# Loading and splitting the second chunk of the per-layer gate early, with products of ones in the norm

## The edit

The second chunk of `w_ple_gate` (columns 256 to 511) no longer goes through `raw`. It is loaded in sixteen pieces of 128 x 128 behind the loads of eight pairs of gate and up chunks, into `gw_raw`, which shares its memory with `gw_lo`. ScalarE and VectorE split it in one instruction each beside the second group of the down projection. The first chunk now goes through its ordinary slot; in `two_chunks` the aside pair serves u = 1. The remaining gate chunks and all chunks behind them have a number one lower, so they use the other slot. The splits that stood before and inside the norm are gone; those of the third gate chunk stand behind tiles 3 and 5. TensorE issues ten 128 x 128 products of ones into bank 7 after the sums of squares.

```diff
--- before.py
+++ after.py
@@ -57,7 +57,7 @@
 
 
 STAGES = [("qkv_in", 3, 3), ("conv_in", 4, 4), ("q", 2, 4), ("kv", 1, 3), ("ple_w", 1, 0), ("mix_out", 4, 4), ("ple", 0, 4),
-          ("gate_up", 22, 22), ("down", 12, 4), ("ple_gate", 4, 4), ("even_dqk", 4, 4), ("even_v0", 2, 2),
+          ("gate_up", 22, 22), ("down", 12, 4), ("ple_gate", 3, 4), ("even_dqk", 4, 4), ("even_v0", 2, 2),
           ("even_fqk", 4, 4), ("even_v1", 2, 2),
           ("even_out", 4, 4), ("ffn_up0", 16, 16), ("ffn_down0", 16, 4), ("ret_qk", 8, 8), ("ret_v", 8, 8),
           ("ret_g", 8, 8), ("ret_out", 8, 4), ("ffn_up1", 16, 16), ("ffn_down1", 16, 4)]
@@ -68,7 +68,7 @@
 for _name, _nc, _np in STAGES:
     C0[_name], P0[_name], E0[_name], PER[_name] = len(CHUNK_END), _p, _e, max(1, _nc // max(1, _np))
     _n = max(_nc, _np) if _np else 0
-    CHUNK_END += [_e + (_n * (j + 1)) // _nc if _name != "kv" else _e + _n for j in range(_nc)]
+    CHUNK_END += [_e + _n if _name == "kv" else _e + (1, 3, 4)[j] if _name == "ple_gate" else _e + (_n * (j + 1)) // _nc for j in range(_nc)]
     _p, _e = _p + _np, _e + _n
 C0["ple"] = C0["ple_w"]
 CHUNKS = len(CHUNK_END)
@@ -154,7 +154,7 @@
     return isinstance(i, int) and i == 0
 
 
-BY_TURNS = {c for name, n in (("qkv_in", 2), ("conv_in", 4), ("mix_out", 4), ("gate_up", 22), ("down", 12), ("ple_gate", 4), ("ret_g", 8),
+BY_TURNS = {c for name, n in (("qkv_in", 2), ("conv_in", 4), ("mix_out", 4), ("gate_up", 22), ("down", 12), ("ple_gate", 3), ("ret_g", 8),
                               ("ret_out", 8)) for c in range(C0[name], C0[name] + n)}
 BEGINS = {c: at0 for name, first, n, at0 in (("ret_qk", 0, 4, 32), ("ret_v", 0, 8, 48), ("ffn_up1", 0, 16, 32))
           for c in range(C0[name] + first, C0[name] + first + n)}
@@ -321,6 +321,7 @@
         xr_at = f1.at
         gw_hi, gw_lo = (nc.alloc_sbuf_tensor_at(name, [P, CH], F32R, offset=arena0 + at0 + 4 * (2 * META + FT * N1))
                         for name, at0 in (("gw_hi", 0), ("gw_lo", 4 * FT2 * N2)))
+        gw_raw = nc.alloc_sbuf_tensor_at("gw_raw", [P, CH], F32, offset=arena0 + 4 * FT2 * N2 + 4 * (2 * META + FT * N1))
         assert 2 * META + FT * N1 + CH <= FT2 * N2
 
         assert f0_at + 8 * FT2 * XS - 4 * META <= xr_at
@@ -407,6 +408,7 @@
         u_s_done, u_max, u_exp, u_alone, u_pn, u_t_done, u_pT, u_pv, u_out, u_fhi, u_flo = (sem(n) for n in ("u_s_done", "u_max", "u_exp", "u_alone", "u_pn", "u_t_done", "u_pT", "u_pv", "u_out", "u_fhi", "u_flo"))
         gv_scaled, t0_ready, t1_ready, taps_ready, ge_ready, f_mul, f_hi, f_ready = (sem(n) for n in ("gv_scaled", "t0_ready", "t1_ready", "taps_ready", "ge_ready", "f_mul", "f_hi", "f_ready"))
         sig_ready = sem("sig_ready")
+        gate_in, gate_hi, gate_lo = sem("gate_in"), sem("gate_hi"), sem("gate_lo")
         qk_hi, q_twice, qk_ready, even_v_out, even_v_turned, ve_ready, fb_done, fz_ready, fl_ready = (sem(n) for n in ("qk_hi", "q_twice", "qk_ready", "even_v_out", "even_v_turned", "ve_ready", "fb_done", "fz_ready", "fl_ready"))
         rows_set, cum_ready, cum_hi, cum_lo = (sem(n) for n in ("rows_set", "cum_ready", "cum_hi", "cum_lo"))
         lam_sum, lam_exp, lam_one, lam_done = (sem(n) for n in ("lam_sum", "lam_exp", "lam_one", "lam_done"))
@@ -591,9 +593,18 @@
                     load(c + 2 * i, c % 2, (d[:, :, 0:P], rows(a["w_ffn_gate"][0], KD)[:, :, col]),
                          (d[:, :, P:2 * P], rows(a["w_ffn_up"][0], KD)[:, :, col]))
 
-            repeat(sp, FT // 2, gate_up)
+            def gate_rows(k, col):
+                sp.dma_start(gw_raw[:, 256 * k + col:256 * k + col + P], a["w_ple_gate"][0][P * k:P * k + P, N1 + col:N1 + col + P]).then_inc(gate_in, 16)
+
+            for i in range(FT // 2):
+                gate_up(i)
+                if 2 <= i < 10:
+                    gate_rows(i - 2, 0)
+                    gate_rows(i - 2, P)
             deep("down", a["w_ffn_down"][0], FT)
-            loop("ple_gate", 4, a["w_ple_gate"][0], KD)
+            for j, col in enumerate((0, 512, 768)):
+                c = C0["ple_gate"] + j
+                columns(c, c % 2, a["w_ple_gate"][0], KD, col)
             ew = a["even_w_in_2"][0]
 
             for j, col in enumerate([0, 256, 512, 768, 1024, 1280, 1536, 1792, 2048, 2304, 2560, 2816]):
@@ -1109,11 +1120,13 @@
                 if j < 3:
                     split_at(C0["down"] + 3 * j + 3)
                 else:
-                    split_aside(C0["ple_gate"], gw_hi, 0)
-                    split_aside(C0["ple_gate"], gw_hi, 1)
+                    split_at(C0["ple_gate"])
                 if j < 2:
                     for k in (4 * j + 2, 4 * j + 3):
                         squares(S_E, k, e[:, k, :])
+                if j == 1:
+                    act.wait_ge(gate_in, 16 * 2 * KD)
+                    A(gw_hi[:, :], gw_raw[:, :], ACT.Copy).then_inc(gate_hi, 1)
                 if j == 2:
                     rms(S_E)
                 for m in range(2):
@@ -1125,16 +1138,12 @@
                         squares(S_FFN, 2 * j + m, ps[2 * ((P0["down"] + j) % 2) + m][:, 0:N1], done=E0["down"] + 12)
                 if j < 3:
                     split_at(C0["down"] + 3 * j + 4)
-            split_at(C0["ple_gate"] + 1, (0,))
             rms(S_FFN)
             for k in range(KD):
                 act.wait_ge(h_ready, k + 1)
                 A(x1h[:, k, :], h[:, k, META:], ACT.Copy).then_inc(xh_ready, 1)
-                c = C0["ple_gate"] + 2
-                if k == 2:
-                    split_at(c - 1, (1,))
-                if k in (4, 6):
-                    split_hi(c % 2, c // 2, CHUNK_END[C0["down"] + 10], (k // 2 - 2,))
+                if k in (3, 5):
+                    split_at(C0["ple_gate"] + 1, (k // 2 - 1,))
 
             nc.scalar.preload_act_table(ACT.Sigmoid)
             for j in range(4):
@@ -1146,12 +1155,12 @@
                     ins = A(ra[:, k % 4, 0:N1], ps[2 * (p % 2) + m][:, 0:N1], ACT.Sigmoid)
                     ins.then_inc(sig_ready, 1)
                 if j > 0:
-                    split_at(C0["ple_gate"] + j + 2, (0, 1) if j < 3 else (0,))
+                    split_at(C0["ple_gate"] + j + 1, (0, 1) if j < 3 else (0,))
                 for m in range(2):
                     k = 2 * j + m
                     act.wait_ge(h_ready, KD + k + 1)
                     A(xeh[:, k, :], h[:, k, :], ACT.Copy).then_inc(xh_ready, 1)
-            split_at(C0["ple_gate"] + 5, (1,))
+            split_at(C0["ple_gate"] + 4, (1,))
 
             def qk_high(c, turn, chunk):
 
@@ -1385,9 +1394,7 @@
                     V.tensor_tensor(w_half(wlo, c, s), raw_half(raw, c, s), f32(w_half(whi, c, s)), ALU.subtract).then_inc(w_lo_ready, 1)
 
             def split_at(c, halves=(0, 1)):
-                if c == C0["ple_gate"]:
-                    split_aside(c, gw_hi, gw_lo, halves)
-                elif c == C0["gate_up"]:
+                if c == C0["gate_up"]:
                     split_aside(c, fw_hi, fw_lo, halves)
                 elif c < CHUNKS:
                     split_lo(c, c % 2, halves)
@@ -1698,6 +1705,9 @@
 
             def finish_e(j):
 
+                if j == 1:
+                    dve.wait_ge(gate_hi, 1)
+                    V.tensor_tensor(gw_lo[:, :], gw_raw[:, :], f32(gw_hi)[:, :], ALU.subtract).then_inc(gate_lo, 1)
                 if j >= 2:
                     dve.wait_ge(rstd_ready, S_E + 1)
                     for k in range(4 * (j - 2), 4 * (j - 1)):
@@ -1725,10 +1735,8 @@
                 branch(name, per, put, low if j < 3 else None, columns)
 
             branch("down", 3, plain, aside=finish_e)
-            split_at(C0["ple_gate"] + 1, (0,))
-            post_norm(S_FFN, "g_ffn_post", (0, None, X_PLE), h_ready, KD,
-                      lambda k: split_at(C0["ple_gate"] + 1, (1,)) if k == 4 else None)
-            split_at(C0["ple_gate"] + 2)
+            post_norm(S_FFN, "g_ffn_post", (0, None, X_PLE), h_ready, KD)
+            split_at(C0["ple_gate"] + 1)
 
             dve.wait_ge(e_ready, KD)
             for j in range(4):
@@ -2132,10 +2140,10 @@
 
 
             TOK1 = slice(0, N1)
-            def warm(n):
+            def warm(n, bank=3):
 
                 for _ in range(n):
-                    T.matmul(ps[3][:, 0:P], ones[:, :], ones[:, :], start=True, stop=True)
+                    T.matmul(ps[bank][:, 0:P], ones[:, :], ones[:, :], start=True, stop=True)
 
             pe.wait_ge(set_up, 1)
             warm(10)
@@ -2361,11 +2369,12 @@
 
             def two_chunks(name, weights, ready, free, beside=None):
 
-
                 c = C0[name]
 
                 def step(u, k):
-                    if k % 4 == 0:
+                    if name == "ple_gate" and u == 1:
+                        pe.wait_ge(gate_lo, 1)
+                    elif k % 4 == 0:
                         pe.wait_ge(w_lo_ready, 2 * (c + u) + 1 + k // 4)
                     for dst, col, _ in pair(name, u, N1):
```

(5 more changed lines are left out.)

## The program it belongs to

```python
def first_block(...):
    ...
        ffn = conv_gated_ffn(rms_norm(h, g_ffn_pre[i]), w_ffn_gate[i], w_ffn_up[i],
                             ffn_dw_w[i], ffn_dw_b[i], w_ffn_down[i])
        h = h + rms_norm(ffn, g_ffn_post[i])
        e = rms_norm(p[i] @ w_ple_proj[i], g_ple[i])
        h = h + jax.nn.sigmoid(h @ w_ple_gate[i]) * e
    return h
```

## Baseline

| | us |
|---|---|
| median of 3 runs | 1096.2 (1095.54 to 1096.66) |
| profiled execution, its own time | 1096.92 |
| its span in the profile | 1095.1 |
| TensorE matmul busy | 1074.8 (98%) |
| VectorE busy | 784.3 (72%) |
| ScalarE busy | 615.4 (56%) |
| GpSimd busy | 347.9 (32%) |
| granted TensorE clock, mean of the core | 0.997 |
| moved by DMA | 182.10 MB, 166 GB/s |

### One profiled run, no edit

The page is one execution under the profiler, slowest core; times in us unless marked ns, Lnnn a source line. Parts: engine busy times, 40 slices in busy tenths (PEclk is TensorE's granted clock), DMA queues, the critical chain, the costliest instruction groups (busy, mean ns, idle before and its releaser), DMA issues.

```text
span 1095.1 us, 21644 instructions
## 1 busy us (share of the span) xinstructions
PE 1074.8 (98%) x8589; PEld 1028.8 (94%) x8589; DVE 784.3 (72%) x1399; ACT 615.4 (56%) x1180; POOL 347.9 (32%) x383
## 2 busy tenths in 40 slices
PE   9999999999989999999999999999999999999997
PEld 8977999999989999899999999999989999999886
DVE  5877589887579777868788544795566566998356
ACT  5657566556446657766565443674336555666432
POOL 3102423334302402145666111300033343876000
PEclk9999999999999999999999999999999999999999
DMA  8463447774656723225555565655414657555552
GB/s 239 130 198 118 118 126 210 197 194 153 211 183 200 220 82 117 78 78 192 168 180 163 180 196 167 230 174 185 154 40 143 205 166 219 192 187 172 199 193 97
DMA packets 195063, 182.10 MB, mean 166 GB/s; under 512 B 6896, under 2 KB 184467, under 8 KB 194835
## 3 DMA queue, kind: packets, MB, share of 16 engines
q1 hardware_dynamic: 193987, 175.74, 51.3%
q0 software_dynamic: 976, 4.99, 1.4%
HBM read 177.33 MB, written 1.05 MB: 163 GB/s over the span
## 4 chain that ended last, share of the span: by engine, by line
PE 88%; DVE 5%; ACT 3%; DMA 2%; issue 1%; POOL 0%; SPq 0%; DVEq 0%; ACTq 0%; POOLq 0%
PE ps L2052 24%; PE ps L2053 23%; PE ps L2054 23%; DVE wlo L1385 3%; PE ps L2665 2%; PE ps L2664 2%; PE ps L2663 2%; DMA raw<-ffn_w 1%; PE ps L2497 1%; PE ps L2229 1%; ACT whi L839 1%; PE ps L2630 1%; PE ps L2608 1%; PE ps L2480 1%; PE ps L2264 1%
## 5 line engine op out<-in xcount | busy, mean ns | idle before, releaser
L1385 DVE TENSOR_TENSOR wlo<-raw,whi 128x1024 fp32r<-128x1024 f32 x316 | 395.8, 1289 | 164.1 <-ACT whi L839 163.0
L839 ACT ACTIVATE whi<-raw 128x1024 fp32r<-128x1024 f32 x315 | 317.5, 1051 | 178.0 <-PE ps L2054 116.5
L2052 PE MATMUL ps<-xh,whi 128*128 128x256 f32 (+1 forms) x880 | 248.0, 282 | 0.5 <-DVE wlo L1385 0.4
L2053 PE MATMUL ps<-xl,whi 128*128 128x256 f32 (+1 forms) x880 | 245.5, 279 | 0.0
L2054 PE MATMUL ps<-xh,wlo 128*128 128x256 f32 (+1 forms) x880 | 245.4, 279 | 0.0
L2052 PE MATMUL ps<-xrh,whi 128*128 128x274 f32 (+2 forms) x832 | 240.7, 289 | 1.2 <-DVE wlo L1385 1.2
L2054 PE MATMUL ps<-xrh,wlo 128*128 128x274 f32 (+2 forms) x832 | 237.6, 286 | 0.0
L2053 PE MATMUL ps<-xrl,whi 128*128 128x274 f32 (+2 forms) x832 | 237.6, 286 | 0.0
L2052 PEld LDWEIGHTS ps<-xh,whi 128*128 128x128 f32 x880 | 165.8, 188 | 1.8 <-DVE wlo L1385 0.8
L2053 PEld LDWEIGHTS ps<-xl,whi 128*128 128x128 f32 x880 | 165.8, 188 | 0.1
L2054 PEld LDWEIGHTS ps<-xh,wlo 128*128 128x128 f32 x880 | 165.8, 188 | 0.0
(11 more groups left out here) (388 smaller groups left out, 2066.3 us busy)
## 6 DMA issues: line engine op xcount, KB each, us to landing
raw<-ffn_w SPq DMA_DIRECT2D x128, 512.0 KB, 4.6
raw<-ret_w_in SPq DMA_DIRECT2D x48, 512.0 KB, 4.5
raw<-even_w_in SPq DMA_DIRECT2D x24, 512.0 KB, 4.8
raw<-w_ffn_gate SPq DMA_DIRECT2D x22, 512.0 KB, 4.0
raw<-w_ffn_up SPq DMA_DIRECT2D x22, 512.0 KB, 5.3
raw<-w_ffn_down SPq DMA_DIRECT2D x16, 512.0 KB, 4.5
raw<-ret_w_out SPq DMA_DIRECT2D x16, 512.0 KB, 4.1
raw<-w_in SPq DMA_DIRECT2D x11, 512.0 KB, 5.3
```

Source lines behind the costliest of these rows:

```text
L839: A(w_half(whi, 2 * use + slot, s), raw_half(raw, 2 * use + slot, s), ACT.Copy).then_inc(w_hi_ready, 1)
L1385: V.tensor_tensor(w_half(wlo, c, s), raw_half(raw, c, s), f32(w_half(whi, c, s)), ALU.subtract).then_inc(w_lo_ready, 1)
L2052: T.matmul(dst, w[0], x[0], start=first, stop=False)
L2053: T.matmul(dst, w[0], x[1], start=False, stop=False)
```

## Timing with the edit

Change in run time: -0.2%.

| | before | after |
|---|---|---|
| median | 1096.2 us (1095.42 to 1097.26, 17 executions) | 1093.69 us (1093.17 to 1095.63, 17 executions) |
| profiled execution, its own time | 1096.92 us | 1093.69 us |
| its span | 1095.1 us | 1091.9 us |
| first product of the norm's statistic to the first sigmoid | 17.39 us | 15.20 us |
| mean granted clock of the profiled execution | 0.997 | 0.998 |

The ratio is 0.998, with a 95% interval of 0.9974 to 0.9987: a gain of 2.5 us, inside 1.4 to 2.9 us.

A forecast was written before the change was run, and what follows sets the result against it. TensorE, busy 98% of the span, was taken as the bound; an earlier gate and a held clock gain 1.9 to 2.0 us, less 0 to 0.3 us for the moved split: 1094.2 us, 8 times in 10 between 1093.2 and 1095.9.

The forecast's parts named there:

- The clock stays at 1.00: Start of the per-layer-embedding gate: ten products of ones leave under 1 us idle; 96 matmuls take 10.5 to 10.9 us.
- The gate starts 0.6 us earlier: Norm before the gate: rstd no longer waits behind a 1.23 us VectorE split, so the gate starts near 325.5.
- VectorE keeps up: Norm and gate, 326.1 to 338.2: VectorE, 10.96 us busy, loses at least its 1.23 us mid-norm piece.
- The moved low split: Down projection: some 2.4 us of VectorE delays the weight split begun at 293.16 by 1.4 us, costing 0 to 0.3 us.
- the sixteen loads: Gate and up chunks: the added loads might make chunks land late, 0.3 us for each of eight pairs.
- The sum, 1.9 to 2.0 us: Norm and gate: the pair of chunks ends near 336.3 instead of 338.2, and all behind it shifts.
- The strongest way to a slower kernel: No slack, late chunks: 0.3 us per pair, 0.5 us in down projection, 1097.1 us; slower by over 0.2%: 0.12.
- the term for the pair of chunks: First two gate chunks: 96 matmuls at 0.109 to 0.113 us take 10.5 to 10.9 us, ending near 336.3.

## Looking back

### Why the prediction was right

The kernel went from 1096.2 to 1093.69 us. The main cause is the granted clock of TensorE at the start of the gate, together with a norm that keeps up with it. Before, TensorE idled 3.48 us in the norm, and of the next 4.20 us it spent most at 1.2 GHz: 22 matmuls there instead of the 36 that it starts at 2.4 GHz. With ten products of ones in the gap and the splits out of the norm it idles 0.67 us, the clock stays, and the pair of gate chunks takes 10.53 us instead of 12.14.

Cut into three pieces, the eight profiles show that the gain lies in this stretch alone. "Stretch" is from the first product of the norm's statistic (its sum of squares) to the first sigmoid of the gate; all in us.

| kernel | ahead | stretch | behind |
|---|---|---|---|
| before | 320.9 | 17.39 | 756.8 |
| before, second profile | 320.8 | 17.52 | 755.7 |
| before, with ten ones | 321.0 | 16.82 | 755.8 |
| changed | 321.0 | 15.20 | 755.7 |
| changed, five ones | 321.3 | 15.26 | 755.8 |
| changed, no ones | 321.8 | 15.26 | 755.5 |
| changed, no ones, second profile | 321.3 | 15.20 | 755.6 |
| changed, no ones, third profile | 321.7 | 16.79 | 755.6 |

Behind the stretch all agree within 0.3 us but the first (a wait of 1.21 us, told below). So the new numbers and slots of the later chunks cost and give nothing. Ahead of it they differ by up to 1.0 us: 0.5 us in the last row is a wait in the down projection, told below, and the rest stands before the first of the added loads, which is issued at 159 us; behind that TensorE is busy throughout in all the others.

- *The clock stays at 1.00, by the sum worth some 1.3 to 1.4 us.* It stayed, and the pair became 1.61 us shorter. The prediction gave 10.5 to 10.9 us for 96 matmuls, and it was 10.53. The ten products took 2.39 us where it estimated 2.1, which costs nothing: the gate's first product came 4.67 us after the statistic's with them and 4.67 to 4.68 us without. That the ones hold the clock is shown best in the kernel before, with nothing moved: with the ones added, the mean granted clock of the whole execution was 0.999 in 9 of 11 executions, and without them at most 0.998 in all 27 on the same chip. In the changed kernel, taking the ones out gave one profile with the fall against two without it (16.79 us against 15.20 and 15.26 in the stretch), and medians of 1095.38 and 1095.41 us in two sets instead of 1093.69. Against the kernel before in the same set these were gains of 0.8 and 1.5 us, where the whole change gained 2.5. Their 95% intervals (0.9986 to 1.0003 and 0.9975 to 0.9998, as ratios) touch or overlap that of the whole change (0.9974 to 0.9987), so in time the share of the ones is likely and not closely measured. It isn't so that the clock always falls without ones: after 2.90 us of idle it held in two of three profiles, on which the prediction, which expected less than a microsecond of idle, didn't depend. After the 3.5 us of the kernel before it fell in both profiles. The Trainium skill, "TensorE: Matmul & The Clock Gate", Part 1, says of a kernel's start that the count of slow matmuls of one and the same kernel changes from run to run. The trace agrees for this later fall: the three profiles without ones start 36, 36 and 22 matmuls in the gate's first 4.20 us.
- *The gate starts 0.6 us earlier, as rstd and the norm's first product no longer stand behind the split.* It was 0.58 us (5.25 to 4.67 us from the first statistic product).
- *VectorE keeps up once its piece in mid-norm is gone.* Right, and needed. With the ones alone and the splits left in place, the clock held, but TensorE started after 5.40 us and waited another 0.61 us behind the low split in mid-norm; up to the sigmoid it was 16.82 us against 17.39. So each half is worth about as little without the other: 0.57 us for the ones alone, 0.60 us for the moved splits when the clock falls, 2.19 us for both. (These are sizes of the stretch in one profile each; in the median, the ones alone gained 0.8 us, which isn't clear of noise.) At the low clock the slow products hide the split; at the high clock the split stands in their way. The prediction added its terms for the whole change only and didn't say this.
- *The moved low split pushes another weight split 1.4 us later, at 0 to 0.3 us of cost; the sixteen loads are harmless.* The split came 1.33 us later, and TensorE was busy in all of 160 to 314 us, while the sixteen loads ran and behind them. The low split itself took 2.62 us where the prediction had 2.4. In one of the five profiles with the moved split TensorE waited 0.49 us in the down projection. The chain behind that wait begins with a load of `w_ffn_down` that landed late and doesn't run through the moved split; whether the added loads have a part in it isn't shown. The strongest way to a slower kernel, late gate and up chunks, didn't occur.
- *The sum, 1.9 to 2.0 us.* The stretch itself gave 2.19 us, because the term for the pair of chunks was a little small: the prediction put its end near 336.3 from a start near 325.5. The median moved by 2.5 us, with an interval of 1.4 to 2.9; the 0.3 us between the two are within it and have no cause shown here.

The profiled spans differ by 3.2 us, and reading that as the gain would have been wrong: 1.21 us of it was a wait behind one weight load of 9.09 us late in the kernel before, which a second profile of that kernel doesn't have.

### What to carry to other kernels

Where a busy TensorE idles around three microseconds in a dependency chain (here statistic, rstd, first tile), read the granted clock of the stretch behind the gap as well as the gap. Products of ones into a free bank cost nothing there if they end before the real work is ready (the gate started 4.67 us after the statistic with them and without), but look first at what the other engines do in that stretch: as soon as TensorE runs at full clock, work that it used to hide becomes a wait, here of 0.61 us. Measure such a pair of edits together as well as apart, and don't take the difference of two spans for the gain without looking for chance waits far from the change.

### What the runs showed of the hardware

- Idle stretches of the same length, 2.90 us, in the same kernel ended once with the low clock (22 matmuls in the next 4.20 us) and twice without (36). With 3.5 us it was the low clock in two of two profiles; with 0.67, 1.40 and 1.79 us in none of three.
- One long idle stretch isn't needed. In one of the eight profiles the granted clock fell at 105 us, in the first attention (0.50 from 107 to 109 us), where the longest idle stretch of TensorE from 99 us on was 0.81 us; in the other seven it held there.
- A fall at the gate's start cost the same each time: the first 4.20 us ran at a mean clock of 0.59, with 22 matmuls, in all three profiles that had it. In the stretch behind, with TensorE busy throughout, the clock was 1.00 again.
- A float32 product of ones, 128 x 128, took 0.24 us at full clock (2.39 us for ten); a float32r matmul over 256 columns starts every 0.11 us.
- One load of 512 KB took 9.09 us where the loads of the same tensor had a median of 4.6 us, and cost TensorE 1.21 us in that execution.
